# The products of the odd K pages split between VectorE and ScalarE, with other slots for loads, query rows and gates

### What is the reference?

```python
def sb_block(q, k, v, bias, q_pos, k_pos):
    z = jnp.einsum('bhqd,bhkd->bhqk', q.astype(jnp.float32), k.astype(jnp.float32)) * (SB_HEAD_DIM ** -0.5)
    z = z + bias.astype(jnp.float32)[None, :, None, None]
    mask = k_pos[None, :] < q_pos[:, None]
    log_beta = jax.nn.log_sigmoid(z)
    log_keep = jnp.where(mask, jax.nn.log_sigmoid(-z), 0.0)
    tail = lax.cumsum(log_keep, axis=3, reverse=True) - log_keep
    a = jnp.where(mask, jnp.exp(log_beta + tail), 0.0)
    return jnp.einsum('bhqk,bhkd->bhqd', a, v.astype(jnp.float32))

def decoder_layer(x, c, ...):
    mod = (jax.nn.silu(c) @ w_ada + b_ada)[:, None, :]
    sh1, sc1, gt1, sh2, sc2, gt2 = jnp.split(mod, N_MOD, axis=-1)
    h = rmsnorm(x, g_pre_mix) * (1.0 + sc1) + sh1
    m, k_rows, v_rows, s_new = token_mixer(h, w_in, ...)
    x = x + gt1 * rmsnorm(m, g_post_mix)
    h = rmsnorm(x, g_pre_ffn) * (1.0 + sc2) + sh2
    f = (jax.nn.silu(h @ w_ffn_gate) * (h @ w_ffn_up)) @ w_ffn_down
    x = x + gt2 * rmsnorm(f, g_post_ffn)
```

### What does the change do?

For odd K pages VectorE makes the product in one instruction over all heads, and ScalarE sums each head with eight activations in the slot after; even pages stay as they were. Semaphore k_mul orders the two, and GpSimd's queue looks at odd pages one slot later. The adaLN pieces are loaded one slot later, the last query rows move from slots 59 and 60 to 61 and 62 and into another PSUM bank, the gates move one slot earlier, and some VectorE and ScalarE steps change their place within or between slots.

```diff
--- before.py
+++ after.py
@@ -255,15 +255,15 @@
         A_SLOT.update({32 + k: s for k, s in enumerate(
             (96, 97, 98, 100, 101, 102, 103, 104, 105, 106, 107, 108, 110, 111, 112, 114))})
 
-        A_LOAD = {n: A_SLOT[ADA_BEFORE[n]] + 3 for n in range(35, 48) if n not in (38, 39)}
+        A_LOAD = {n: A_SLOT[ADA_BEFORE[n]] + 4 for n in range(35, 48) if n not in (38, 39)}
         A_LOAD.update({32: 94, 33: 95, 34: 98, 38: 101, 39: 102, 48: 113, 49: 116, 50: 118, 51: 120, 52: 121})
         A_AT = {s: n for n, s in A_SLOT.items()}
         TURN_AT = {20: 2, 55: 3, 115: 4}
         KP_SLOT = [20 + 2 * n // 3 if n < 18 else 32 + n - 18 if n < 36 else 50 + 2 * (n - 36) // 3 for n in range(TS * PAGES)]
         KP_AT = {s: [n for n in range(TS * PAGES) if KP_SLOT[n] == s] for s in KP_SLOT}
         KP_PLACE = [n % 5 if n % 5 < 4 else 4 if n < 34 else 5 if n < 54 else 6 for n in range(TS * PAGES)]
-        QB_SLOT = [s + h for s in (17, 22, 27, 35, 43, 49, 56, 59) for h in range(2)]
-        QB_BANK = [7] * 12 + [4] * 4
+        QB_SLOT = [s + h for s in (17, 22, 27, 35, 43, 49, 56, 61) for h in range(2)]
+        QB_BANK = [7] * 12 + [4] * 2 + [5] * 2
         QB_AT = {s: i for i, s in enumerate(QB_SLOT)}
         VGT_AT = {41: 0, 42: 1, 48: 2, 53: 3}
         DEC_SLOT = [62 + e for e in range(24)]
@@ -313,7 +313,7 @@
         wg_split, glow_mm, glow_ready = sem("wg_split"), sem("glow_mm"), sem("glow_ready")
         g_mm, gate_out, g_ln, g_scan, alp_ready = sem("g_mm"), sem("gate_out"), sem("g_ln"), sem("g_scan"), sem("alp_ready")
         srow_tr, srow_ready, qlo_ready, qb_mm, qb_ready = sem("srow_tr"), sem("srow_ready"), sem("qlo_ready"), sem("qb_mm"), sem("qb_ready")
-        k_even, k_odd = sem("k_even"), sem("k_odd")
+        k_mul, k_even, k_odd = sem("k_mul"), sem("k_even"), sem("k_odd")
         t_diff, t_exp, t_mul, t_mm, t_mask = sem("t_diff"), sem("t_exp"), sem("t_mul"), sem("t_mm"), sem("t_mask")
         att_cross, pick_ready = sem("att_cross"), sem("pick_ready")
         kft_tr, kft_ready, g_st, sfin_ready, g_o, g_oev = sem("kft_tr"), sem("kft_ready"), sem("g_st"), sem("sfin_ready"), sem("g_o"), sem("g_oev")
@@ -422,7 +422,7 @@
                         ada_load(n)
                     if 16 <= n < 18 and s == 22 + n - 16:
                         ada_load(n)
-                    if 18 <= n < 32 and s == A_SLOT[n - 2] + 3:
+                    if 18 <= n < 32 and s == A_SLOT[n - 2] + 4:
                         ada_load(n)
                     if A_LOAD.get(n) == s:
                         if n in (32, 33):
@@ -592,7 +592,7 @@
 
                     v_page(4)
                 for n in range(5, TS * PAGES):
-                    if s == KP_SLOT[n - 5]:
+                    if s == KP_SLOT[n - 5] + (n - 5) % 2:
                         k_page(n)
                 if s in (53, 55):
                     v_page(s - 53)
@@ -750,6 +750,14 @@
                     act.wait_ge(k_odd, 4 * (b - 1))
                 s.activation(QBC[:, b % 2, half * 512:half * 512 + 512], ps[:, QB_BANK[i], :], ACT.Copy).then_inc(qb_ready, 1)
 
+            def page_sums(n):
+                act.wait_ge(k_mul, n // 2 + 1)
+                b, pg = divmod(n, PAGES)
+                for h in range(H):
+                    kp = KPG[KP_PLACE[n]][:, h * DH:(h + 1) * DH]
+                    ins = s.activation(kp, kp, ACT.Copy, accum_out=ZD[:, b, pg * H + h:pg * H + h + 1])
+                ins.then_inc(k_odd, 1)
+
             def tree_exp(n):
                 act.wait_ge(t_diff, n + 1 if n < 7 else n)
                 s.activation(RG[n % 2][:, :, :], RG[n % 2][:, :, :], ACT.Exp, scale=1.0 / 16).then_inc(t_exp, 1)
@@ -860,11 +868,11 @@
                 if st == 5:
                     act.wait_ge(glow_mm, 1)
                     s.activation(GLOW[:, :], ps[0:RANK, 5, 0:T], ACT.Copy).then_inc(glow_ready, 1)
+                if st == 9:
+                    gate_logs()
                 if st == 10:
-                    gate_logs()
-                if st == 11:
                     gate_logs2()
-                if st == 14:
+                if st == 13:
                     act.wait_ge(g_scan, GH * TB)
                     s.activation(ALP[:, :, :], GATE[:, :, TP:T], ACT.Exp, scale=-1.0 / 16).then_inc(alp_ready, 1)
                 if st == 17:
@@ -945,6 +953,7 @@
                 if st == 90:
                     v_tok(0, 4)
                 if st == 92:
+                    rs(rstd[0:64, :], rvar[0:64, :], 2)
                     v_tok(1, 4)
                 if st == 93:
                     sb_result(0, 4)
@@ -972,8 +981,9 @@
                 if st == 101:
                     sb_high(2)
                     sb_high(3)
-                if st == 91:
-                    rs(rstd[0:64, :], rvar[0:64, :], 2)
+                for n in KP_AT.get(st - 1, ()):
+                    if n % 2:
+                        page_sums(n)
                 if st % UPC == UPC - 1:
                     evac_frees(st // UPC)
                     for m in range(3 if st // UPC < NIN + NOUT - 1 else 0):
@@ -1222,13 +1232,16 @@
                 kp = KPG[KP_PLACE[n]]
                 dve.wait_ge(kpage_in[n % 5], 16 * (n // 5 + 1))
                 dve.wait_ge(qb_ready, 2 * b + 2)
-
-                pg = n % PAGES
-                for h in range(H):
-                    hs = slice(h * DH, (h + 1) * DH)
-                    ins = v.scalar_tensor_tensor(kp[:, hs], kp[:, hs], 1.0, QBC[:, b % 2, hs], ALU.mult, ALU.mult,
-                                                 accum_out=ZD[:, b, pg * H + h:pg * H + h + 1])
-                ins.then_inc(k_odd if n % 2 else k_even, 1)
+                if n % 2:
+                    v.tensor_tensor(kp[:, :], kp[:, :], QBC[:, b % 2, :], ALU.mult).then_inc(k_mul, 1)
+                else:
+
+                    pg = n % PAGES
+                    for h in range(H):
+                        hs = slice(h * DH, (h + 1) * DH)
+                        ins = v.scalar_tensor_tensor(kp[:, hs], kp[:, hs], 1.0, QBC[:, b % 2, hs], ALU.mult, ALU.mult,
+                                                     accum_out=ZD[:, b, pg * H + h:pg * H + h + 1])
+                    ins.then_inc(k_even, 1)
 
             def halves(t, n):
                 return t.rearrange("p h (j n) -> p h j n", n=n)
@@ -1404,29 +1417,24 @@
             def slot(st):
                 if 0 < st < NSLOT - 3:
                     lo(st + 3)
-
-                if st - 1 in DEC_AT:
-                    dec_take(DEC_AT[st - 1])
-                if st - 1 in TURN_AT:
-                    mod_part(TURN_AT[st - 1])
                 if st == 0:
                     dve.wait_ge(wg_split, 1)
                     v.tensor_tensor(WGL[:, :, :], WG[:, :, :], WGH[:, :, :].bitcast(F32), ALU.subtract).then_inc(wg_split, 1)
-                if st == 7:
+                if st == 6:
                     for h in range(3):
                         gate(h)
-                if st == 9:
+                if st == 8:
                     gate(3)
-                if st == 12:
+                if st == 11:
                     dve.wait_ge(g_ln, 1)
                     softplus(GU[:, :, :], GE[:, :, :], GL[:, :, :], GATE[:, :, :], GATE[:, :, :], None)
+                if st == 12:
+                    scans()
                 if st == 13:
-                    scans()
-                if st == 14:
                     dve.wait_ge(g_scan, GH * TB)
                     link(v.tensor_copy(TOT[:, :, 1:2], CB[:, :, TP - 1:TP]))
                     link(v.tensor_tensor(TOT[:, :, 0:1], CB[:, :, P - 1:P], CB[:, :, TP - 1:TP], ALU.add))
-                if st == 15:
+                if st == 14:
                     link(v.memset(ATT[:, :, :, :], 0.0))
 
                     v.memset(QHL[:, :].bitcast(F32), 0.0).then_inc(pick_ready, 1)
@@ -1456,6 +1464,8 @@
                     ins.then_inc(qlo_ready, 1)
                 for n in KP_AT.get(st, ()):
                     page_product(n)
+                if st - 1 in TURN_AT:
+                    mod_part(TURN_AT[st - 1])
                 if st == 25:
                     dve.wait_ge(bank_out, 12)
                     v.tensor_scalar(PGQ[:, 0:GH, :], PGQ[:, 0:GH, :], GLA_SCALE, None, ALU.mult).then_inc(alp_ready, 1)
@@ -1482,6 +1492,8 @@
                 if st == 50:
                     dve.wait_ge(bank_out, 24)
                     v.tensor_copy(VSMP[:, :, :], PK[:, :, TP:T]).then_inc(vsmp_ready, 1)
+                if st - 1 in DEC_AT:
+                    dec_take(DEC_AT[st - 1])
                 if st == 70:
                     dec_scores(1)
                 if st == 72:
@@ -1869,6 +1881,8 @@
                     pe.wait_ge(vg_ready, {8: 2, 10: 3}[i])
                 if i == 12:
                     pe.wait_ge(mod_done, 4)
+                if i == 14:
+                    pe.wait_ge(qlo_ready, 3)
                 pick = PICK[0:32 + TS, b:b + 1].to_broadcast([32 + TS, P])
                 cs = slice(half * 512, half * 512 + 512)
```

(5 more changed lines are left out.)

### Where does the old version spend its time?

How to read it: one execution, slowest core, us unless ns; L and a number is a source line. 1 busy time by engine, 2 the same in 40 slices (tenths; PEclk the granted TensorE clock), 3 DMA queues, 4 the chain that set the end, 5 groups by cost and what they waited for, 6 DMA issues and landing times.

```text
span 1516.4 us, 29219 instructions
## 1 busy us (share of the span) xinstructions
PE 1447.2 (95%) x11298; PEld 1280.3 (84%) x11298; DVE 926.8 (61%) x1949; ACT 591.8 (39%) x768; POOL 96.8 (6%) x189
## 2 busy tenths in 40 slices
PE   7779998999799999998999999999999999999997
PEld 2247786887568787796899999999999999999996
DVE  2143598996787666457656666566665564446445
ACT  1023334443345554336443434434344343343333
POOL 0000311112322200100000000000000000000000
PEclk9879999999899999999999999999999999999998
DMA  9999999999999977987765565565665655555551
GB/s 370 421 346 366 383 400 372 348 324 394 388 384 325 342 259 282 398 311 274 253 182 181 169 190 180 178 181 179 181 180 176 184 180 181 178 181 176 183 168 58
DMA packets 138275, 394.46 MB, mean 260 GB/s; under 512 B 12874, under 2 KB 17137, under 8 KB 125377
## 3 DMA queue, kind: packets, MB, share of 16 engines
q1 hardware_dynamic: 117730, 319.39, 61.8%
q0 software_dynamic: 20464, 74.00, 12.7%
HBM read 382.14 MB, written 11.21 MB: 259 GB/s over the span
## 4 chain that ended last, share of the span: by engine, by line
PE 81%; DMA 9%; DVE 6%; ACT 2%; issue 1%; POOLq 0%; SPq 0%; POOL 0%; ACTq 0%; DVEq 0%
PE ps L1832 24%; PE ps L1833 23%; PE ps L1834 23%; PE ps L1758 4%; DMA ada_s<-in_w_ada 4%; DVE k_page L1229 2%; DMA v_page<-in_cache_v 2%; DMA raw<-in_w_in 2%; PE ps L1964 1%; DMA ada_r<-in_w_ada 1%; DVE w_lo L1182 1%; PE ps L1890 1%; PE ps L1809 1%; PE ps L1993 0%; ACT w_hi L680 0%
## 5 line engine op out<-in xcount | busy, mean ns | idle before, releaser
L1832 PE MATMUL ps<-h_hi,w_hi 128*128 128x264 f32 x2304 | 665.6, 289 | 5.6 <-DVE h_lo L1170 3.6
L1833 PE MATMUL ps<-h_lo,w_hi 128*128 128x264 f32 x2304 | 656.5, 285 | 0.0
L1834 PE MATMUL ps<-h_hi,w_lo 128*128 128x264 f32 x2304 | 656.0, 285 | 0.0
L1689 DVE TENSOR_TENSOR w_lo<-raw,w_hi 128x1024 fp32r<-128x1024 f32 x256 | 309.5, 1214 | 283.8 <-ACT w_hi L985 282.5
L1832 PEld LDWEIGHTS ps<-h_hi,w_hi 128*128 128x128 f32 x2304 | 435.8, 189 | 50.8 <-issue 37.2
L985 ACT ACTIVATE w_hi<-raw 128x1024 fp32r<-128x1024 f32 x264 | 278.4, 1059 | 405.0 <-PE ps L1834 398.5
L1833 PEld LDWEIGHTS ps<-h_lo,w_hi 128*128 128x128 f32 x2304 | 435.2, 189 | 0.1
L1834 PEld LDWEIGHTS ps<-h_hi,w_lo 128*128 128x128 f32 x2304 | 434.2, 188 | 0.0
L1182 DVE TENSOR_TENSOR w_lo<-raw,w_hi 128x1024 fp32r<-128x1024 f32 x136 | 166.0, 1222 | 155.1 <-ACT w_hi L680 148.0
L680 ACT ACTIVATE w_hi<-raw 128x1024 fp32r<-128x1024 f32 x128 | 135.2, 1057 | 262.4 <-PE ps L1834 211.7
L1833 PE MATMUL ps<-act_lo,w_hi 128*128 (+1 forms) x704 | 200.4, 285 | 0.0
(11 more groups left out here) (316 smaller groups left out, 1115.5 us busy)
## 6 DMA issues: line engine op xcount, KB each, us to landing
ada_r<-in_w_ada SPq DMA_DIRECT2D x64, 1024.0 KB, 9.2
raw<-in_w_in SPq DMA_DIRECT2D x96, 512.0 KB, 8.5
raw<-in_w_ffn_gate SPq DMA_DIRECT2D x88, 512.0 KB, 3.6
raw<-in_w_ffn_up SPq DMA_DIRECT2D x88, 512.0 KB, 3.8
raw<-in_w_ffn_down SPq DMA_DIRECT2D x88, 512.0 KB, 3.8
ada_s<-in_w_ada SPq DMA_DIRECT2D x32, 1024.0 KB, 13.4
k_page<-in_cache_k POOLq DMA_DIRECT2D x64, 512.0 KB, 7.9
v_page<-in_cache_v POOLq DMA_DIRECT2D x38, 512.0 KB, 8.1
```

Of the source, the lines that this page charges most:

```text
L1689: v.tensor_tensor(LO[:, u % 4, :], RAW[:, u % 4, :], HI[:, u % 4, :].bitcast(F32), ALU.subtract)\
L1832: mm(out, w_hi, xh, start=first, stop=False)
L1833: mm(out, w_hi, xl, start=False, stop=False)
L1834: return mm(out, w_lo, xh, start=False, stop=last)
```

### What were the times without the change?

| | before |
|---|---|
| median of 3 runs | 1516.66 us (1515.99 to 1518.07) |
| the profiled execution | 1518.07 us, span 1516.4 us |
| PE busy | 1447.2 us (95%) |
| DVE busy | 926.8 us (61%) |
| ACT busy | 591.8 us (39%) |
| DMA, mean over the span | 260 GB/s |

### What did the forecast say?

TensorE, busy 95% of the span, was taken as the bound, so gains had to come from its waits or clock in the first 760 us. 4.7 + 1.2 - 2, about 4 us, gave 1512.5 us, range 1502 to 1528 us.

### Faster or slower?

Change in run time: +0.63%.

The changed kernel took 1528.24 us (median of 5 runs, 1525.54 to 1529.69) against 1518.07 us (1515.99 to 1520.72) on the same chip: a ratio of 1.0063, 95% interval 1.0045 to 1.0083, so about 10 us slower. The profiled execution took 1527.67 us.

A forecast was written before the change was run, and what follows sets the result against it.

The forecast's parts named there:

- the sum: Whole kernel: two removed TensorE waits, 4.7 and 1.2 us, less 2 us for a new one, about 4 us gained.
- one wait alone, 6.2 us between 225 and 250 us: TensorE's 6.2 us wait for an ada_r transfer; it may stay, since a later load cancels VectorE's gain.
- The fear that such loads land late "slot after slot": adaLN pieces loaded one slot later might land late repeatedly; one of two ways to end slower, near 1522 us, slower 0.41.
- The page terms: Odd K pages: VectorE saves 0.53 us each, 17 us in all; ScalarE gains 2.4 us a page, 78 us in all.
- The 1.2 us that the sum gave the pages: TensorE's 1.2 us wait for the tree product behind VectorE's pages, to be removed by the lighter pages.
- The other fear: ScalarE's sums delay w_hi and odd-page release in crowded slots, so VectorE, then TensorE wait; near 1522 us, slower 0.41.
- The wait of 4.7 us for q_bcast: TensorE's 4.7 us wait in the first 760 us, to be removed by the later rows of q.
- 2 us for the new wait on the last query rows: New wait on qlo_ready after the query rows move later; 2 us taken off the gain.

### Why was the prediction wrong?

**Main cause.** The kernel became 10 us slower because of four small moves in time: the gates one slot earlier, the root of the GLA norm one slot later on ScalarE, and the adaLN pieces 18 to 31 and 35 to 47 loaded one slot later. With the gates, the root and the later pieces put back, the ratio to the kernel before fell from 1.0063 to 1.0014; with pieces 18 to 31 put back as well, to 0.9993 (0.9983 to 1.0003), no difference that can be measured. The split of the pages, the centre of the change, is not the cause: alone in the kernel before it took 1514.84 us, ratio 0.9976. By these ratios the split gains about 3.6 us, the gates, the root and the later pieces cost 7.4, pieces 18 to 31 cost 3.2, and the rest of the change (query rows, VectorE's order) about 2.6, the least certain of the four.

**The step that failed: the sum had no term for the moves.** It counted the page work and the query rows, and left out the gates and the root. Each of these two moves one end of a hand-over and leaves the other where it was. The gate's matmul came into slot 5, in which ScalarE, behind a w_hi waiting for its weights, makes g_low: a wait of 1.78 us, and 1.7 us more at a granted clock of 0.72. The trace of the kernel before shows that margin, 1.7 us, so the wait could have been priced. The root was put into ScalarE's next slot, while VectorE still asked for it in the slot before: it stood 5.14 us, and TensorE 2.09 us for what VectorE made next.

**The later adaLN loads were taken as neutral, and they cost.** The prediction set the weights that then came first against the later piece, and looked at one wait alone, 6.2 us between 225 and 250 us, which it thought might stay. It did in the main (4.8 us there, and 1.7 us in a new wait near 348 us). But piece 43 passed from ahead of a transfer of 2112 KB to behind it, and TensorE waited 2.27 us, 3.9 us with the clock. For pieces 18 to 31 the price is 3.2 us by the times, the distance between the kernels with three and with four moves put back; the profiled executions of these two show 2.3 us less of waits for such pieces, but end at the same place. The fear that such loads land late "slot after slot" was half right: of pieces 35 to 47 one was waited for, the one behind the large transfer.

**The page terms were right in size.** 17 us less on VectorE were forecast and 16.1 us measured; 78 us more on ScalarE and 72.3 us. The 1.2 us that the sum gave the pages was too little: the split alone gained 3.6 us (2.0 to 5.3). In its trace TensorE waits 3.6 us for ada_r instead of 6.2, and the tree's 1.2 us are gone; that the loads came earlier because VectorE was done with w_lo earlier is a likely reading and was not tested.

**The other fear was wrong.** It said that the sums in ScalarE's queue delay w_hi and the release of odd pages until VectorE and then TensorE wait. VectorE did wait for K pages, 6.4 us with the split alone against 0.1 before, but that kernel has the same sums and is faster. ScalarE had the time in its waits: from 100 to 760 us w_hi waited 47.5 us for raw weights before and 29.0 us with the split alone.

**The query rows: gain and price about as forecast, VectorE's order left out.** The wait of 4.7 us for q_bcast went as forecast. Taken back were to be 2 us for the new wait on the last query rows; it was 2.3 us, for vgs_rows (4.4 us with all four moves put back). Beside it an earlier query row, whose slot did not change, waited 1.8 us for mod_t, which VectorE now makes behind the pages of its slot, and the sample tokens' matmuls on the GLA state 4.6 us for state_s: waits for which the sum had no term either. They come in place of others (v_page 3.2 us instead of 8.5), and the order was not run alone.

**What stays open.** How the 7.4 us divide between gates, root and pieces 35 to 47. In the traces the steps are 3.3, 2.2 and 3.9 us, and each goes when its move is put back; but put back singly they gave ratios of 1.0056, 1.0063 and 1.0053, with intervals of about 0.15% to either side, together 0.17% less than the changed kernel instead of the 0.49% of all three. Three differences that are each uncertain by more than 0.2% do not contradict the sum, nor do they show the shares. The gates' step itself was 3.3 to 4.9 us from one execution to the next. The query rows and VectorE's new order were not run alone; beside the split they seem to cost rather than to give (0.9993 with them, 0.9976 without, intervals that just overlap). Nor were the four moves put alone into the kernel before.

### What carries over to other kernels?

List every move in a diff, also one of a single slot, and for each read from the trace when the producer ends and when the consumer asks; a margin under one slot is a wait to be priced, and a wait that idles TensorE cost here between once and about twice its length. In a queue with several kinds of loads, look at what a shifted load passes: with piece 43 issued ahead of one large transfer again, its wait of 2.27 us was gone. Put a many-part change back in groups before blaming its largest part.

### What did the runs show of the hardware?

- **A short wait can cost clock, and need not.** After a wait of 1.78 us, and after one of 2.27 us, the granted clock was 0.72 over the next 6 us; matmuls of the same form then start 0.22 us apart instead of 0.12, the half of 2.4 GHz. After the wait of 2.09 us for sb_a the clock stayed at 1.00. Even the same wait differs: that for mod_t, 1.75 or 1.76 us, was followed by 6 us at full clock in the changed kernel and by 6 us at 0.72 with piece 43 loaded earlier, two programs that are alike up to there. So the length of a wait alone does not tell its price. In the Trainium skill, "TensorE: Matmul & The Clock Gate", section "What's actually happening", the throttled state is the default and activity releases it; the trace agrees for the wait of 1.78 us, with full clock again by 134.4 us while the work goes on. The rows behind the wait for mod_t, first of the changed kernel, then with piece 43 loaded earlier (the third number from the end is the granted clock):

```profile
360.08:366.08 6.00, 6.00 (x40) 4.46 (x41) 2.36 (x3) 4.25 (x19) 2.90 (x5) 1.00 1.04 396
```

```profile
361.30:367.30 6.00, 6.00 (x33) 4.04 (x33) 2.12 (x2) 2.93 (x17) 2.42 (x5) 0.72 1.03 395
```

- **One queue served two loads in order.** Piece 43, issued 3.2 us after x_old on the same queue, was there 16.7 us after its issue, 3.9 us after x_old had landed (16.0 us from its issue); ahead of x_old it was not waited for. The Trainium skill, "DMA: Bandwidth & Descriptors", section "Queues, rings and completion order", has each DMA engine consume a queue's descriptors in ring order; the trace agrees as far as these two transfers show.
- **Accumulator reads on ScalarE are nearly free.** Each of the 256 activations of 128x128 is followed by a read of 189 ns, yet the next starts 0.29 us after the last, about one activation's own length (297 ns).
